# Multiplications of constants between the sums of squares that end seven row stages

## The chip, the cores and the metric

One Trainium2 chip; the program runs on one of its cores. The metric is the device time of one execution in microseconds (us): the median of three runs of the kernel before is 3422.15 us, the lowest 3417.08, the highest 3429.79.

## What is computed

The reference runs two transformer-like blocks over 256 latent and 256 context tokens of width 1024, all in 32-bit floats: a mixer of two gated recurrences, an RWKV mixer, convolutional feed-forward layers, two attention layers, a dense feed-forward layer and a mixture of experts. What matters here stands between those layers: a product with a weight matrix, and then a root-mean-square norm over the 1024 features of each token.

```python
y = act @ w                                             # w: (K * 128) x 1024
def rmsnorm(x, g):
    return x * lax.rsqrt(jnp.mean(x * x, axis=-1) + 1e-6) * g
```

The change adds nothing to this result: what it multiplies is read by nobody.

## The kernel before, in words

Activations lie feature-major: a tensor of 1024 features is 8 chunks of 128 partitions, and each chunk has one column per token (512 columns for both token groups, 256 for the latent ones). The program is a chain of stages. Each stage is one `engines_block`, and all five engines meet at its end (line 206): no engine begins the next stage before the slowest has finished this one.

`row_stage` (L1435) is the stage of "streamed weight rows". It multiplies activations by a weight matrix whose rows come in chunks of 128 (`K` chunks, from DMA). ScalarE cuts each weight chunk into a leading part, VectorE makes the rest, and TensorE adds three products per output chunk (L1478) into eight PSUM banks, one bank for each of the eight output chunks `c`. In the last weight chunk, each bank that is done is signalled (`banks_done`); then VectorE stores it (`store`, L1517), ScalarE squares what was stored (L1499, signal `squares_ready`), and TensorE sums the squares over the partitions with a matrix of ones (`sum_squares`, L1535). VectorE may have more to do after the stores: sums for a later stage's modulation (`m.add`, L1519, which lands on L620).

`sum_squares` cuts the token columns into four quarters and runs them side by side in four 32-column strips of the array, all into bank 0. In 32-bit float each multiplication is two records in the trace, so one chunk is 8 records of 128 columns where the stage holds 512 tokens, and of 64 columns where it holds 256. The name 128*32 in a row is the array shape of these, 128*128 that of a full-width multiplication.

Seven stages of the program go through `row_stage`: two with 512 tokens (stores at L5015 and L2568) and five with 256 (L3438, L2695, and three times L3461). I number them one to seven in their order of time. `gated_stage` (L4858) ends with the same sums but has a loop of its own.

After each of the seven comes `norm_stage` (L935): ScalarE loads a table if it needs one and takes the square root of bank 0 (L978, L991), VectorE inverts it (L1045), and TensorE spreads the result over the partitions (L1032). Where two norms follow each other in one stage, a second L1032 comes later. The next weights are fetched by SP from the start of that stage.

`keep_busy` (L1123) multiplies the constant matrix of ones by constants into a bank that nobody reads then. It exists already at the start of several stages (L1467), at the end of norm stages (L1036), and once per score of the attention stage (L3876), there with the same 256 columns that the change uses.

```python
for _ in range(n):
    core.nc.tensor.matmul(core.bank(bank)[:, cols], st.C("ones"), st.const[:, cols], start=True, stop=True)
```

Of the kernel before, what the change touches and what calls it, by code (L numbers as in the profile page):

```python
# [1122 lines left out]
def keep_busy(core, st, bank, n, cols=slice(0, 512)):  # L1123

    for _ in range(n):
        core.nc.tensor.matmul(core.bank(bank)[:, cols], st.C("ones"), st.const[:, cols], start=True, stop=True)  # L1128
# [306 lines left out]
def row_stage(core, st, g, T, rhs, lo, places, store, squares, squared, sums=(), ops_per_row=1.0, sums_from=0):  # L1435

    nc = core.nc
    K, S = g.chunks, len(places)
    with ExitStack() as ctx, core.engines_block() as block:
        x_hi = core.sb("x_hi", [P, 4, T], ctx=ctx)
        x = XParts(core, K, rhs, x_hi, lo)
        halves = lambda k: (slice(0, 2), slice(2, 4)) if k == 0 else (slice(0, 4),)
        cut, rested, consumed, banks_done, taken = (core.counter(f"{g.key}_{n}") for n in ("cut", "rested", "consumed", "banks_done", "taken"))
        squares_ready = core.counter(f"{g.key}_squares_ready")
        for m in dict.fromkeys(sums):
            m.ring_in(ctx)  # L1450

        @block.sync
        def _(sp):
            for k in range(g.begun, K):
                if k >= g.slots:
                    sp.wait_ge(rested.sem, rested.at(k - g.slots + 2))
                g.load(sp, k)

        if sums:
            @block.gpsimd  # L1460
            def _(pool):
                for m in sums:
                    m.load(pool, "pool")

        @block.tensor
        def _(pe):
            keep_busy(core, st, 7, 1)  # L1467
            for k in range(K):
                x.wait(pe, k)
                pe.wait_ge(rested.sem, rested.at(k + 2 if k else 1))  # L1470
                hi, lo_k = places[k % S]
                for c in range(DC):
                    if k == 0 and c == DC // 2:
                        pe.wait_ge(rested.sem, rested.at(2))
                    w_hi, w_lo = (w[:, c // 2, c % 2 * P:(c % 2 + 1) * P].bitcast(F32R) for w in (hi, lo_k))
                    y_hi, y_lo = (y.bitcast(F32R) for y in x(k))
                    for i, (w, y) in enumerate(((w_hi, y_hi), (w_hi, y_lo), (w_lo, y_hi))):
                        ins = nc.tensor.matmul(core.bank(c)[:, 0:T], w, y, start=k == 0 and i == 0, stop=k == K - 1 and i == 2)  # L1478
                    if k == K - 1:
                        ins.then_inc(banks_done.sem, 1)  # L1480
                if k < K - 1:
                    ins.then_inc(consumed.sem, 1)
            for c in range(DC):
                pe.wait_ge(squares_ready.sem, squares_ready.at(c + 1))
                sum_squares(core, st, squares, c)

        @block.scalar
        def _(act):
            for k in range(K):
                x.cut_chunk(act, k, consumed)  # L1490
                landed = g.landed[k % g.slots]
                act.wait_ge(landed.sem, landed.at(16 * (k // g.slots) + 16))
                if k >= S:
                    act.wait_ge(consumed.sem, consumed.at(k - S + 1))
                for q in halves(k):
                    nc.scalar.activation(places[k % S][0][:, q].bitcast(F32R), g.raw(k)[:, q], ACT.Copy).then_inc(cut.sem, 1)
            for c in range(DC):
                act.wait_ge(taken.sem, taken.at(c + 1))
                nc.scalar.activation(squares[:, c], squared(c), ACT.Square).then_inc(squares_ready.sem, 1)  # L1499

        @block.vector
        def _(dve):
            waiting, done = list(sums), 0
            for k in range(K):
                x.rest_of_chunk(dve, k)
                hi, lo_k = places[k % S]
                for i, q in enumerate(halves(k)):
                    dve.wait_ge(cut.sem, cut.at(k + 2 if k else i + 1))
                    nc.vector.tensor_tensor(lo_k[:, q].bitcast(F32R), g.raw(k)[:, q], hi[:, q], ALU.subtract).then_inc(rested.sem, 1)
                while waiting and done + waiting[0].ops_of(waiting[0].taken) <= (k + 1 - sums_from) * ops_per_row:  # L1510
                    done += waiting[0].ops_of(waiting[0].taken)
                    if sums_from:
                        dve.wait_ge(rested.sem, rested.at(sums_from + 1))
                    waiting.pop(0).add(dve)
            for c in range(DC):
                dve.wait_ge(banks_done.sem, banks_done.at(c + 1))
                store(c, core.bank(c)[:, 0:T]).then_inc(taken.sem, 1)  # L1517
            for m in waiting:
                m.add(dve)  # L1519

        cut.n += K + 1
        rested.n += K + 1
        consumed.n += K - 1
        banks_done.n += DC
        taken.n += DC
        squares_ready.n += DC
        g.settle()
        x.settle()


def sum_squares(core, st, squares, c):

    w = squares.shape[2] // 4
    for g in range(4):
        ins = core.nc.tensor.matmul(core.bank(0)[32 * g:32 * g + 32, 0:w], st.C("ones")[:, 0:32], squares[:, c, g * w:(g + 1) * w], start=c == 0, stop=c == DC - 1)  # L1535
    return ins
# [1027 lines left out]
def ffn_down_stage(core, st, weights, sums):  # L2564

    H0, H1, Y0, Y1 = st.parts.wide
    row_stage(core, st, weights.down, TT, lambda k: weights.h[:, k], lambda k: weights.h_lo[:, k], [H0, st.parts.const, H1, Y0, Y1],
              lambda c, bank: core.nc.vector.tensor_copy(st.Y[:, c], bank), st.H, lambda c: st.Y[:, c], sums=[sums] * (len(sums.items) - sums.taken), ops_per_row=2.5)  # L2568
# [123 lines left out]
def ffn_latent_down_stage(core, st, weights, sums, n_sums):  # L2692
    p = st.parts
    row_stage(core, st, weights.down, LAT, lambda k: weights.h[:, k], lambda k: weights.h_lo[:, k], [p.X_ctx, p.Y_ctx, p.const, p.H_lats],
              lambda c, bank: core.nc.vector.tensor_copy(st.Y[:, c, LATS], bank), st.H[:, :, 0:CTX], lambda c: st.Y[:, c, LATS], sums=[sums] * n_sums)  # L2695
# [728 lines left out]
def rwkv_layer(core, st, scope):  # L3424

    nc, A = core.nc, st.A
    lat = slice(CTX, TT)
    w_o = RowGemm(core, scope, "row", A["rw_w_o"][0], 4, place=[*in_masks(st), st.H[:, 0:4, 0:CTX], st.H[:, 4:8, 0:CTX]])
    with ExitStack() as heads:
        rw = Rwkv(core, st, heads)  # L3430
        rwkv_project(core, st, rw, heads)
        rwkv_scan_stage(core, st, rw)
        rwkv_out_stage(core, st, rw, [w_o])
    sums = ada_sums(core, st, 0).sums_in(scope)
    with ExitStack() as ctx:
        places = [tuple(core.sb(f"out_{n}{i}", [P, 4, 256], ctx=ctx)[:] for n in ("hi", "lo")) for i in range(4)]
        row_stage(core, st, w_o, LAT, lambda k: st.H[:, k, LATS], lambda k: st.parts.H[:, k, LATS], places,
                  lambda c, bank: nc.vector.tensor_copy(st.Y[:, c, LATS], bank), st.X[:, :, 0:CTX], lambda c: st.Y[:, c, LATS], sums=[sums] * 12, ops_per_row=1.5)  # L3438
    return sums
# [1612 lines left out]
```

## Time and profile before

| | |
|---|---|
| median of three runs | 3422.15 us |
| profiled execution, own time | 3412.84 us |
| its span | 3411.0 us |
| TensorE matmul (PE) busy | 3122.6 us (92%) |
| VectorE (DVE) busy | 2435.7 us (71%) |
| ScalarE (ACT) busy | 1834.4 us (54%) |
| GpSimd (POOL) busy | 491.2 us (14%) |

The span runs from the first to the last instruction; the execution's time is 1.84 us more. PE is the matmul side of TensorE and PEld its weight loads, which have rows of their own. Every time in a row is counted from the start of the span. A row of the timeline merges consecutive instructions of one line; its second number runs from the start of the first to the end of the last. A row's x64 counts records. PEclk is the granted share of TensorE's full clock, so 1.00 is 2.4 GHz and 0.50 is 1.2 GHz.

### The profile page before, as it was taken

The page shows a single profiled execution, that of the slowest core. Times are in us where ns is not written, and L with a number is a line of the kernel's source. Part 1 is how long each engine was busy: PE and PEld are TensorE (multiplying, and loading weights), DVE is VectorE, ACT ScalarE, POOL GpSimd, SP SyncE. Part 2 cuts the span into 40 slices and gives each one's busy share as a digit, 9 for nine tenths or more (in the row PEclk, how much of TensorE's full clock was granted, in tenths as well). Part 3 has the DMA queues.
Part 4 walks back from the last instruction along what each step waited for, and adds up shares of the span by engine and source line. Part 5 has one row for each costly group of instructions (what it writes and reads, how often), then busy time and mean ns, then how long its engine had stood idle before and what let it go on. Part 6 is the DMA issues. An engine that isn't in the chain of part 4 may idle for free. (4 is left out here: it accounts for less than half of the span.)

```text
span 3411.0 us, 68419 instructions
## 1 busy us (share of the span) xinstructions
PE 3122.6 (92%) x27432; PEld 2607.4 (76%) x27432; DVE 2435.7 (71%) x3715; ACT 1834.4 (54%) x3101; POOL 491.2 (14%) x502
## 2 busy tenths in 40 slices
PE   5998889999888798879999999998999999999997
PEld 3775456887675687768987898866888988988896
DVE  4867675449675544576876688555799999999996
ACT  2433334223322675435444544664788888888875
POOL 0000004441100221107613111331000000000000
PEclk8999989999999999989989999997999999999998
DMA  6530033437141000037662596601899999999995
GB/s 239 154 105 1 1 113 125 148 108 251 59 141 31 3 5 4 5 131 230 232 209 87 198 377 253 178 26 69 288 364 353 374 360 361 373 356 362 367 359 190
DMA packets 287027, 647.24 MB, mean 190 GB/s; under 512 B 24445, under 2 KB 144361, under 8 KB 286505
## 3 DMA queue, kind: packets, MB, share of 16 engines
q1 hardware_dynamic: 265881, 567.86, 47.1%
q0 software_dynamic: 20160, 73.41, 5.9%
q8 instruction: 191, 3.13, 0.4%
q10 hardware_dynamic: 720, 2.23, 0.2%
q14 instruction: 75, 0.61, 0.1%
HBM read 642.39 MB, written 1.05 MB: 189 GB/s over the span
## 5 line engine op out<-in xcount | busy, mean ns | idle before, releaser
L4827 DVE TENSOR_TENSOR weights_lo<-raw_ring,weights_hi 128x896 fp32r<-128x896 f32 (+1 forms) x376 | 413.4, 1126 | 51.5 <-ACT weights_hi L4780 41.7
L4780 ACT ACTIVATE weights_hi<-raw_ring 128x896 fp32r<-128x896 f32 (+1 forms) x376 | 366.9, 986 | 91.7 <-PE bank_pair L4750 90.5
L4750 PE MATMUL bank_pair<-weights_hi,expert_x_hi 128*128 128x448 f32 x1024 | 295.1, 369 | 5.1 <-DVE weights_lo L4827 5.1
L4750 PE MATMUL bank_pair<-weights_lo,expert_x_hi 128*128 128x448 f32 x1024 | 292.8, 367 | 0.0
L4750 PE MATMUL bank_pair<-weights_hi,expert_x_lo 128*128 128x448 f32 x1024 | 292.8, 367 | 0.0
L4827 DVE TENSOR_TENSOR weights_lo<-H,weights_hi 128x896 fp32r<-128x896 f32 (+1 forms) x240 | 264.8, 1134 | 23.6 <-ACT weights_hi L4780 14.5
L4780 ACT ACTIVATE weights_hi<-H 128x896 fp32r<-128x896 f32 (+1 forms) x240 | 236.8, 990 | 68.8 <-PE bank_pair L4750 68.8
L2663 DVE SCALAR_TENSOR_TENSOR conv<-bank_pair,vec,conv 128x189 f32<-128x189 f32 (+3 forms) x396 | 138.6, 430 | 142.3 <-ACT conv L2623 142.3
L4750 PEld LDWEIGHTS bank_pair<-weights_hi,expert_x_hi 128*128 128x128 f32 x1024 | 190.1, 189 | 21.7 <-issue 5.0
L4750 PEld LDWEIGHTS bank_pair<-weights_lo,expert_x_hi 128*128 128x128 f32 x1024 | 192.9, 188 | 16.8
L4750 PEld LDWEIGHTS bank_pair<-weights_hi,expert_x_lo 128*128 128x128 f32 x1024 | 192.9, 188 | 16.7
L1105 POOL TENSOR_SCALAR Y<-H,vec 128x256 f32<-128x256 f32 x2 | 1.8, 917 | 1048.9 <-DVE H L1076 1048.9
L1339 PE MATMUL bank_pair<-Y_parts,const_parts 128*128 128x256 f32 (+1 forms) x592 | 145.0, 329 | 1.6 <-DVE H_parts L1384 1.6
L4750 PE MATMUL bank_pair<-weights_hi,hidden_hi 128*128 128x512 f32 x448 | 138.8, 391 | 0.0
L4750 PE MATMUL bank_pair<-weights_hi,hidden_lo 128*128 128x512 f32 x448 | 138.2, 390 | 0.0
L4750 PE MATMUL bank_pair<-weights_lo,hidden_hi 128*128 128x512 f32 x448 | 138.1, 389 | 0.0
L4827 DVE TENSOR_TENSOR weights_lo<-const,weights_hi 128x896 fp32r<-128x896 f32 (+1 forms) x120 | 133.3, 1133 | 2.7 <-ACT weights_hi L4780 0.2
L4780 ACT ACTIVATE weights_hi<-const 128x896 fp32r<-128x896 f32 (+1 forms) x120 | 119.0, 991 | 26.1 <-PE bank_pair L4750 25.1
L620 DVE SCALAR_TENSOR_TENSOR mod_sums_ada<-mod_ring_ada,act,mod_sums_ada 128x1024 f32<-128x1024 f32 x84 | 118.1, 1411 | 5.2 <-DMA mod_ring_ada<-in_w_ada 5.2
L1339 PEld LDWEIGHTS bank_pair<-Y_parts,const_parts 128*128 128x128 f32 x592 | 100.6, 188 | 13.4 <-DVE const_parts L1319 2.4
L1128 PE MATMUL bank_pair<-const 128*128 128x512 f32 (+1 forms) x144 | 80.4, 671 | 29.7 <-PEq L206 29.7
L4750 PEld LDWEIGHTS bank_pair<-weights_lo,hidden_hi 128*128 128x128 f32 x448 | 84.1, 188 | 17.7
(828 smaller groups left out, 8472.2 us busy)
## 6 DMA issues: line engine op xcount, KB each, us to landing
raw_ring<-in_moe_w_gate SPq DMA_DIRECT2D x72, 896.0 KB, 6.7
raw_ring<-in_moe_w_up SPq DMA_DIRECT2D x64, 896.0 KB, 7.2
ring_up<-in_ffn_w_up SPq DMA_DIRECT2D x110, 512.0 KB, 4.3
raw_ring<-in_moe_w_down SPq DMA_DIRECT2D x48, 1024.0 KB, 7.5
mod_ring_ada<-in_w_ada POOLq DMA_DIRECT2D x84, 512.0 KB, 6.3
H<-in_moe_w_up SPq DMA_DIRECT2D x48, 896.0 KB, 7.1
ring_down<-in_ffn_w_down SPq DMA_DIRECT2D x66, 512.0 KB, 6.0
H<-in_moe_w_down SPq DMA_DIRECT2D x32, 1024.0 KB, 7.3
```

The source lines that it names most:

```text
L620: ins = self.core.nc.vector.scalar_tensor_tensor(total, tile, scale, total, ALU.mult, ALU.add)
L1105: nc.gpsimd.tensor_scalar(job.dst(q)[:, h], work[j][:, q, h], job.scale(q, h), None, ALU.mult)
L1128: core.nc.tensor.matmul(core.bank(bank)[:, cols], st.C("ones"), st.const[:, cols], start=True, stop=True)
L1339: ins = self.core.nc.tensor.matmul(self.bank(it, o)[:, 0:T], w, y, start=s == self.begin[o] and k == 0 and a == 0, stop=s == self.end[o] a ...
L2663: ins = nc.vector.scalar_tensor_tensor(out, shifted, tap(w, 2 * it + o), out, ALU.mult, ALU.add)
L4750: ins = nc.tensor.matmul(banks[half][:, 0:b - a], x, w[:, a:b], start=start and i == 0, stop=stop and i == 2)
L4780: nc.scalar.activation(hi[:, u % CUTS, 0:n].bitcast(F32R), raw_part(u), ACT.Copy).then_inc(cut.sem, 1)
L4827: nc.vector.tensor_tensor(lo[:, u % CUTS, 0:n].bitcast(F32R), raw_part(u)[:, 0:n], hi[:, u % CUTS, 0:n], ALU.subtract).then_inc(parted.sem, 1)
```

## The change

After the sum of squares of every output chunk but the first, TensorE multiplies the ones by 256 columns of constants into the right half of bank 1: seven more multiplications in each row stage, the last of them after the last sum. Bank 1 holds output chunk 1, which has been stored and squared before that point; with 256 tokens its right half isn't used at all.

```diff
             for c in range(DC):
                 pe.wait_ge(squares_ready.sem, squares_ready.at(c + 1))
                 sum_squares(core, st, squares, c)
+                if c:
+                    keep_busy(core, st, 1, 1, slice(256, 512))
```

## Rows read from the trace of the kernel before

**Rows 1.** Timeline, end of stage one: start us, us, engine, line, out<-in, count.
```profile
503.05 2.71 ACT L1499 ACTIVATE Y<-H 128x512 f32<-128x512 f32 x4
504.29 1.69 PEld L1535 LDWEIGHTS bank_pair<-Y,const 128*32 128x32 f32 x64 [0.36 <-issue]
504.29 1.95 PE L1535 MATMUL bank_pair<-Y,const 128*32 128x128 f32 x64
506.54 1.28 ACT L978 ACT_TABLE_LOAD   x1 [0.78 <-PEq L206]
```

**Rows 2.** Timeline, end of stage five.
```profile
1915.05 1.68 PE L1535 MATMUL bank_pair<-H,const 128*32 128x64 f32 x64
1917.03 1.28 ACT L978 ACT_TABLE_LOAD   x1 [0.66 <-DVEq L206]
```

**Rows 3.** Timeline, end of stage three.
```profile
1534.50 2.73 ACT L1499 ACTIVATE X<-Y 128x256 f32<-128x256 f32 x8 [7.82 <-DVE Y L3438]
1535.04 2.57 PE L1535 MATMUL bank_pair<-X,const 128*32 128x64 f32 x64
```

**Rows 4.** Timeline, end of stage four.
```profile
1753.89 0.84 PEld L1535 LDWEIGHTS bank_pair<-H,const 128*32 128x32 f32 x56
1754.35 2.47 DVE L620 SCALAR_TENSOR_TENSOR mod_sums_ada<-mod_ring_ada,act,mod_sums_ada 128x1024 f32<-128x1024 f32 x2
1757.10 1.28 ACT L978 ACT_TABLE_LOAD   x1 [2.22 <-PEq L206]
```

**Rows 5.** Timeline, end of stage six.
```profile
2127.06 1.69 PE L1535 MATMUL bank_pair<-H,const 128*32 128x64 f32 x64
2127.84 2.48 DVE L620 SCALAR_TENSOR_TENSOR mod_sums_kv_ada<-mod_ring_kv_ada,act,mod_sums_kv_ada 128x1024 f32<-128x1024 f32 x2
```

**Rows 6.** Timeline, TensorE alone, in an attention stage that has keep_busy.
```profile
1861.54 0.49 PE L3879 MATMUL bank_pair<-kd,q 64*128 64x128 f32 x4
1861.96 0.70 PE L1128 MATMUL bank_pair<-const 128*128 128x256 f32 x2
1862.59 0.49 PE L3879 MATMUL bank_pair<-kd,q 64*128 64x128 f32 x4
```

**Rows 7.** Timeline, TensorE alone, strips followed by a full-width multiplication.
```profile
1480.33 0.64 PE L3352 MATMUL bank_pair<-square,const 128*32 128x256 f32 x8 [0.73 <-ACT square L3379]
1480.89 0.92 PE L3358 MATMUL bank_pair<-rw_gate_hidden,rw_kk 128*128 128x256 f32 x3
```

**Rows 8.** Windows over that attention stage: from:to us, each engine's busy us, PEclk.
```profile
1861.20:1888.00 26.80, 26.20 (x202) 15.45 (x201) 18.25 (x48) 22.95 (x92) 13.18 (x16) 1.00 0.05 21
```

**Rows 9.** Windows over the seven norm stages that follow the row stages.
```profile
core 0: us, PE busy (x) PEld busy (x) DVE busy (x) ACT busy (x) POOL busy (x), PEclk, DMA share, GB/s
506.50:530.00 23.50, 15.93 (x103) 8.30 (x104) 15.86 (x35) 10.94 (x19) 7.44 (x7) 0.64 0.28 90
911.80:929.00 17.20, 12.87 (x140) 8.12 (x141) 11.61 (x29) 8.65 (x16) 6.25 (x4) 0.90 0.01 2
1537.80:1554.00 16.20, 10.10 (x86) 6.01 (x86) 9.36 (x19) 6.35 (x13) 4.01 (x4) 0.58 0.42 131
1757.00:1779.00 22.00, 18.24 (x134) 10.76 (x134) 10.62 (x23) 9.24 (x19) 5.21 (x5) 0.61 0.35 86
1917.00:1926.00 9.00, 6.34 (x14) 3.38 (x14) 3.98 (x8) 4.75 (x9) 1.53 (x3) 0.62 0.72 235
2130.50:2151.50 21.00, 18.37 (x81) 9.67 (x82) 7.74 (x22) 9.28 (x21) 4.31 (x5) 0.66 0.98 313
2346.70:2383.00 36.30, 23.14 (x87) 19.53 (x88) 21.23 (x75) 8.20 (x15) 1.09 (x2) 0.53 0.24 85
```

**Rows 10.** Timeline, norm stages after stages one and two: start, and second spread.
```profile
911.87 1.28 ACT L978 ACT_TABLE_LOAD   x1 [0.78 <-PEq L206]
...
523.35 1.43 PE L1032 MATMUL bank_pair<-norm_root,const 128*128 128x128 f32 x5 [1.47 <-DVE norm_root L1045]
...
928.50 1.16 PE L1032 MATMUL bank_pair<-norm_root,const 128*128 128x128 f32 x8 [1.48 <-DVE norm_root L1045]
```

## The prediction

> **What bounds the kernel now.** The change touches only the ends of seven stages, so the page's totals (TensorE busy for 92% of the span) don't decide; what decides is who is last to reach the meeting of all engines there. I read the timeline around each of the seven ends first, then looked for places where the same multiplication already runs, then asked for the granted clock of the norm stages behind.
>
> At the end of stage one the sums of squares begin at 504.29 us and take 1.95 us as one merged row without a pause, up to 506.24; ScalarE's last squares, 503.05 + 2.71 = 505.76, are done half a microsecond earlier, and the next stage's first work, a table load, begins 0.30 us after TensorE's last sum [rows 1]. So TensorE is last there. The end of stage two has the same rows with the same durations, so one stands for both. In stage five TensorE sums from 1915.05 to 1916.73 and the next stage begins at 1917.03, again 0.30 us later [rows 2]; the row names VectorE's sequencer as releaser, but only because all engines meet there. Stage seven repeats stage five. Stage three ends with TensorE too, at 1535.04 + 2.57 = 1537.61, paced by ScalarE's eight squares, one per 0.33 us [rows 3]. Stages four and six end otherwise: VectorE still adds modulation sums until 1754.35 + 2.47 = 1756.82 and 2127.84 + 2.48 = 2130.32, and the next stage begins 0.28 us after the first of these [rows 4, 5].
>
> So in five of the seven ends any work added to TensorE is on the path at once, and in two it has a cover: in stage six TensorE's sums end at 2127.06 + 1.69 = 2128.75, 1.6 us ahead of VectorE [rows 5], and stage four looks the same.
>
> **The change part by part.** It removes nothing and moves nothing. It adds 7 multiplications in each of 7 stages, 49 in all, which is 98 records, and no wait: bank 1 has been emptied before.
>
> *One added multiplication.* The attention stage has exactly this one, L1128 with 256 columns, between multiplications of another array shape. It begins at 1861.96, and what comes behind it begins at 1862.59: 0.63 us of TensorE, in which nothing else ran [rows 6].
>
> *The sum before it.* At present the chunks of stage one follow each other every 1.69 / 8 = 0.21 us [rows 1], those of 64 columns every 0.84 / 7 = 0.12 us where their squares are ready (56 weight loads are seven chunks) [rows 4]. Followed by a full-width multiplication they get longer. The nearest row is L3352: eight records in the same four strips with 256 columns, from 1480.33 to the full-width L3358 at 1480.89, 0.56 us [rows 7]. The columns alone are twice those of stage one's chunk, 2 x 0.21 = 0.42; the other 0.14 us is for starting in the new shape and leaving it. A chunk of stage one then takes 0.21 + 0.14 = 0.35 and one of 256 tokens 0.12 + 0.14 = 0.26.
>
> *The bounds of both.* From below: only the columns cost. The added multiplication is 256 columns in two records, as many as one L3352 chunk has in its two passes, so 0.42 us, and the sums stay at 0.21 and 0.12. From above: a short chunk costs what L3879's costs ahead of a keep_busy, 1861.54 to 1861.96, 0.42 us for 128 columns [rows 6], which is 0.07 more than I take, 49 x 0.07 = 3.4 us in all. I take the values of the rows with the change's own shapes, 0.63, 0.35 and 0.26.
>
> *The rule that weighs against this.* The Trainium skill's page "TensorE: Matmul & The Clock Gate", section "Step-by-step: what each phase is for", says that the next weights are loaded into the array while the present multiplication runs; the page "TensorEngine Tiling (Array Packing)", section "Key Properties", says that a change of the tiling mode drains TensorE first. By the first alone the price would be the lower bound, 14 us in all (the second rival below); by the second that bound can't hold, and the 0.63 and 0.14 us of the two places in this trace agree with it.
>
> *Stages one and two.* The second chunk begins at 504.29 + 0.21 = 504.50. Seven rounds of 0.35 + 0.63 = 0.98 us end at 511.36, and the last record is drained 0.07 us later (the L1128 row is 0.70 long, its successor starts after 0.63): 511.43 against 506.24, that is 5.2 us longer, twice: 10.4 us. No square is waited for, as the last is ready at 505.76.
>
> *Stages five and seven.* The second chunk begins at 1915.05 + 0.14 = 1915.19; seven rounds of 0.26 + 0.63 = 0.89 us and 0.07 end at 1921.49, against 1916.73: 4.8 us, twice: 9.6 us. The rounds are longer than the squares' spacing (about 0.4 us), so no wait for squares hides any of them.
>
> *Stage three.* The second squares are ready about 1535.3; 6.30 us later is 1541.6, against 1537.61: 4.0 us.
>
> *Stages four and six.* 1753.89 + 0.14 + 6.30 = 1760.33 against VectorE's 1756.82: 3.5 us. 2127.06 + 6.44 = 2133.50 against 2130.32: 3.2 us. TensorE replaces VectorE as the last here; VectorE's cover hides what is missing to the other stages.
>
> Sum: 10.4 + 9.6 + 4.0 + 3.5 + 3.2 = 30.7 us. Every later stage starts later by its part, and nothing takes it back, since the next stage's loads and table load begin only after the meeting. SP's and POOL's queues get no new work.
>
> *What the clock may give back.* Up to the stage ends TensorE's clock is at 2.4 GHz; behind them, with TensorE idle for some 3 us (506.24 to the first spread), it falls to 1.2 GHz for much of the norm stages: granted 0.53 to 0.66 of full in six of seven, 0.90 in the one behind stage two [rows 9]. The change keeps TensorE working up to the meeting, but the idle stretch behind it (table load, root, reciprocal) stays as it is. And the clock is worth little there: the norm stages behind stages one and two have the same two norms over 512 tokens, one at 0.64 and one at 0.90, and from the table load to the second spread they take 523.35 - 506.54 = 16.81 and 928.50 - 911.87 = 16.63 us [rows 1, 10]. TensorE waits for the other engines in them. So 0.26 of the clock was worth 0.2 us. From below this is 0; from above, if all seven ran at full clock, some 0.3 us for each and the first multiplications of the next stage, 5 us in all. I take 1.5 us.
>
> 30.7 - 1.5 = 29 us. The profiled execution took 3412.84 us and would take 3442. It lies 9.3 us under the median of the runs and 4.2 us under the lowest; the stages' sum doesn't hang on that, so I add it to the median: 3422.15 + 29 = 3451 us, 0.85% slower.
>
> **The rivals.**
>
> *The price is columns only.* If weight loads and shape changes hide behind the sums, a round is 0.42 + 0.21 = 0.63 us with 512 tokens and 0.54 with 256. Stages one and two: 504.50 + 4.4 + 0.07 = 508.97, 2.7 us each; five and seven: 1915.19 + 3.78 + 0.07 = 1919.04, 2.3 us each; three 1.5, four 1.1, six 0.8. Together 13.4 us, 3436 us, within what a measurement of this kernel can't tell from no change (0.5%, 17.1 us). For it: the records of L1128 overlap in the trace. Against: the successor's start in rows 6, and the same loss at L3352. 0.12.
>
> *The clock pays for it.* Place: the norm stages and what follows. The seven stretches hold 145.2 us; at the granted shares they spent 2 x (1 - share) of it at 1.2 GHz, 16.9 + 3.4 + 13.6 + 17.2 + 6.8 + 14.3 + 34.1 = 106 us [rows 9]. If the added work held 2.4 GHz through all of it and TensorE were the bound throughout, 53 us would come back, and the time would be 3422 + 31 - 53 = 3400 us, faster. It decides from 31 of the 53 us on, that is where 58% of the low time is TensorE's own. For it: TensorE does stand at 1.2 GHz there. Against: 16.81 against 16.63 us, and the idle stretch that the change leaves. 0.03.
>
> *The clock falls inside the ends.* With the sums spread between pauses the clock could drop to 1.2 GHz before the meeting; the columns of a round (0.63 or 0.54) then take twice as long, 7 x 0.6 = 4.2 us per stage; in half of the stages 15 us more: 3466 us. Against: the attention stage alternates the same way and its granted clock is 1.00 for 26.8 us [rows 8]. 0.05.
>
> *The multiplications don't run* or cost nothing, as nobody reads them: 3422. The trace has the 64 records of the attention stages' identical ones, so they run. 0.01.
>
> **How the numbers follow.** The forecast holds 0.79, with a range of its own of 3443 to 3459 (3.4 us above for the upper bound of the chunk, 5 below for the clock, and some 4 us either way for the median of other runs). The range of 8 in 10 reaches down to the first rival: 3434 to 3460. Slower by over 0.5% means over 3439.3: the forecast without its lowest end, 0.77, and the clock falling, 0.05, make 0.82; within 0.5%: 0.12, 0.01 and 0.02 of the forecast's low end, 0.15; faster: 0.03.
>
> **What would show it.** 98 more records of L1128 with 256 columns, each pair followed by the next sum after 0.63 us; in stage one the table load at 7.4 to 7.5 us after the first sum instead of 2.25; in stages four and six TensorE, not VectorE, as the last; granted clock of the seven norm stages not higher by more than a few hundredths on the whole. Wrong would be: rounds of 0.63 us instead of 0.98 (the price is columns), a TensorE that waits for squares between rounds, or norm stages that get shorter by more than a microsecond each.

## The result and the profile after

The change makes the kernel slower: a median of 3447.65 us (3440.26 to 3454.34, six runs) against 3423.84 us of the kernel before (3416.96 to 3429.79, six runs beside them). The ratio is 1.0074 with a 95% interval of 1.0058 to 1.009, in time +23.8 us by the medians and 19.9 to 30.8 us by the interval. The forecast was 29 us. Every execution compared in this document ran in the fast state but one of E4b (3949.68 us at a granted clock of 0.734, left out of the comparisons); a run of a single execution can't be put in either state.

The page after, its span and the engines' busy time, share and instructions:

```profile
span 3445.7 us, 68615 instructions
PE 3156.3 (92%) x27530; PEld 2618.5 (76%) x27530; DVE 2436.9 (71%) x3715; ACT 1835.3 (53%) x3101; POOL 491.2 (14%) x502
```

The lines after that answer to [rows 1], the end of stage one on the timeline (start, length, engine, line, tiles, count). This part of the file has moved down by two lines, so the sums are at L1537 now.

```profile
508.67 0.64 PE L1537 MATMUL bank_pair<-Y,const 128*32 128x128 f32 x16
509.24 0.70 PE L1128 MATMUL bank_pair<-const 128*128 128x256 f32 x2
509.87 0.43 PE L1537 MATMUL bank_pair<-Y,const 128*32 128x128 f32 x8
510.22 0.70 PE L1128 MATMUL bank_pair<-const 128*128 128x256 f32 x2
510.85 0.42 PE L1537 MATMUL bank_pair<-Y,const 128*32 128x128 f32 x8
...
515.15 0.70 PE L1128 MATMUL bank_pair<-const 128*128 128x256 f32 x2
516.11 1.28 ACT L978 ACT_TABLE_LOAD   x1 [5.98 <-PEq L206]
```

L1128 has 98 records more than before, of 256 columns. What was one row of 64 records in [rows 1] now alternates: a chunk of sums, 509.87 to 510.22, 0.35 us; an added multiplication, 510.22 to 510.85, 0.63 us; 0.98 us in all. The table load of the next stage stands 7.44 us behind the first sum, where it stood 2.25 us behind. ScalarE has been waiting for 5.98 us by then.

The end of stage five on TensorE's timeline answers to [rows 2]:

```profile
1943.36 0.43 PE L1537 MATMUL bank_pair<-H,const 128*32 128x64 f32 x16
1943.72 0.70 PE L1128 MATMUL bank_pair<-const 128*128 128x256 f32 x2
1944.35 0.32 PE L1537 MATMUL bank_pair<-H,const 128*32 128x64 f32 x8
1944.59 0.70 PE L1128 MATMUL bank_pair<-const 128*128 128x256 f32 x2
...
1948.99 0.70 PE L1128 MATMUL bank_pair<-const 128*128 128x256 f32 x2
1952.28 1.10 PE L1032 MATMUL bank_pair<-norm_root,const 128*128 128x64 f32 x8 [2.60 <-DVE norm_root L1045]
```

A chunk of 64 columns takes 0.24 us here (1944.35 to 1944.59). The last line is the norm stage's spread, and it holds the surprise: 1.10 us for eight records. In the kernel before it took 1.97 us, after the same idle time:

```profile
1919.36 1.97 PE L1032 MATMUL bank_pair<-norm_root,const 128*128 128x64 f32 x8 [2.63 <-DVE norm_root L1045]
```

At the end of stage six TensorE, not VectorE, is now last [rows 5]; the table load behind it comes 0.26 us after the last added multiplication (2163.33 + 0.70 = 2164.03):

```profile
2163.33 0.70 PE L1128 MATMUL bank_pair<-const 128*128 128x256 f32 x2
2164.29 1.28 ACT L978 ACT_TABLE_LOAD   x1 [5.27 <-PEq L206]
```

From the first sum to the meeting of the engines (the event at which they pass line 206), and from there to the meeting that ends the norm stage, in us, before and after:

| stage | first sum to meeting | longer by | forecast | norm stage behind |
|---|---|---|---|---|
| one | 2.12 → 7.32 | 5.20 | 5.2 | 25.48 → 24.57 |
| two | 2.12 → 7.32 | 5.20 | 5.2 | 24.38 → 24.40 |
| three | 2.73 → 6.62 | 3.89 | 4.0 | 15.09 → 15.17 |
| four | 3.08 → 6.47 | 3.39 | 3.5 | 20.70 → 20.70 |
| five | 1.85 → 6.47 | 4.62 | 4.8 | 8.09 → 7.00 |
| six | 3.42 → 6.47 | 3.05 | 3.2 | 17.63 → 16.59 |
| seven | 1.86 → 6.47 | 4.61 | 4.8 | 8.09 → 7.00 |
| sum | | 30.0 | 30.7 | −4.0 |

Ends and norm stages together make +26.0 us, inside the interval. The two profiled executions lie 34.6 us apart. The remainder is chiefly in two stages that the change doesn't touch, 3.0 us in the one that begins at 249.3 us after, and 5.2 us in the one that begins at 1145.6 us; how far such a stage varies by itself was measured too (below).

### The profile page after: what moved, and what is told of

Its sections match the earlier page's. It is cut to its first block and busy times, and to the rows that moved or that the text cites. A ratio compares the mean times of both kernels' runs of the same rounds, so it can differ in the third digit from the quotient of the medians.

```text
span 3445.7 us, 68615 instructions
## 1 busy us (share of the span) xinstructions
PE 3156.3 (92%) x27530; PEld 2618.5 (76%) x27530; DVE 2436.9 (71%) x3715; ACT 1835.3 (53%) x3101; POOL 491.2 (14%) x502
## 5 line engine op out<-in xcount | busy, mean ns | idle before, releaser
L1128 PE MATMUL bank_pair<-const 128*128 128x256 f32 (+1 forms) x242 | 113.6, 569 | 31.7 <-PEq L206 31.7
```

## The experiments

**E1, E2, E3: what is a round of 0.98 us made of?** My theory was the forecast's: 0.65 us of columns, and 0.33 us for leaving the strips' array shape, loading the first weights of the new one with nothing running, and coming back. The rival was that 0.98 us is simply what a multiplication costs.

E1 does the same columns inside the strips' own shape, four multiplications of 32 columns of ones beside each other:

```diff
                 sum_squares(core, st, squares, c)
+                if c:
+                    for g in range(4):
+                        nc.tensor.matmul(core.bank(1)[32 * g:32 * g + 32, 256:512], st.C("ones")[:, 0:32], st.const[:, 256:512], start=True, stop=True)
```

> The added multiplication keeps its place and its 256 columns, but runs in the four 32-column strips of the sums, so the array shape never changes and the weight loads are short. Theory (the price is the columns plus shape change and unhidden weight load): a round is 0.21 + 0.43 = 0.64 us with 512 tokens instead of 0.98; from the first sum to the last record about 4.9 us in stages one and two (7.18 with the change, 1.95 before) and about 4.2 us in stages five and seven (6.33 and 1.68). Over all about +13 to +14 us less the 4 us that the clock gave with the change: 3433 us. Rival (any interleaved work breaks the run of sums, whatever its shape): 7.2 and 6.3 us as with the change, 3448 us.

Timeline of the end of stage one, TensorE and the next table load (sums at L1538, the added work at L1488):

```profile
512.60 0.64 PE L1538 MATMUL bank_pair<-Y,const 128*32 128x128 f32 x16
513.06 0.61 PE L1488 MATMUL bank_pair<-const 128*32 128x256 f32 x8
513.49 0.40 PE L1538 MATMUL bank_pair<-Y,const 128*32 128x128 f32 x8
513.71 0.61 PE L1488 MATMUL bank_pair<-const 128*32 128x256 f32 x8
...
517.86 1.28 ACT L978 ACT_TABLE_LOAD   x1 [3.80 <-PEq L206]
```

A round is 513.06 to 513.71, 0.65 us. From the first sum to the last record it is 4.97 and 4.98 us in stages one and two, 4.27 in three, 4.12 in the other four. The number of columns is that of the change, so a third of its round is the change of shape. The time was 3429.06 us against 3423.51, ratio 1.0019 (1.0007 to 1.0031), some 4 us less than the 3433 expected.

E2 leaves the columns as they are and puts all seven multiplications behind the last sum, with one change of shape per stage end:

```diff
                 sum_squares(core, st, squares, c)
+            keep_busy(core, st, 1, 7, slice(256, 512))
```

> The same seven full-width multiplications stand in one run behind the last sum. Theory (shape change is paid per alternation, and between multiplications of one shape the next weights load behind the running one): one shape change, 0.14 us, one first weight load, 0.11, and 7 x 0.43 = 3.0 us behind the sums: 1.95 + 3.3 + 0.1 = 5.3 us in stages one and two, 1.7 + 3.4 = 5.1 in five and seven, 6.0 in three. In all about 22 us before what the clock gives back, 3442 us. Rival (each weight load of 128 columns stands in the open, 0.11 us for each of 14 records): 1.5 us more per stage, 6.9 and 6.6 us, no better than 3449.

The same view of E2 (sums at L1536):

```profile
508.98 1.95 PE L1536 MATMUL bank_pair<-Y,const 128*32 128x128 f32 x64
510.86 3.29 PE L1128 MATMUL bank_pair<-const 128*128 128x256 f32 x14
514.41 1.28 ACT L978 ACT_TABLE_LOAD   x1 [3.97 <-PEq L206]
```

Fourteen records take 3.29 us, about 0.22 us from one to the next, which is their columns alone; their weight loads cost nothing beside them. That agrees with the Trainium skill ("TensorE: Matmul & The Clock Gate", "Step-by-step: what each phase is for"), by which the next weights load while the present multiplication runs. First sum to meeting was 5.31 us in stages one and two, 5.93 in three, 4.71 in four and 5.03 to 5.05 in the others; the ends are 19.2 us longer in all, where about 22 had been expected. The time was 3440.12 us, ratio 1.0052 (1.0037 to 1.0067).

E3 doubles each added multiplication (`n` = 2 in place of 1 in the call that the change adds).

> Two multiplications at each place instead of one. Theory: the second one is in the same shape and costs its columns alone, 0.43 us: 7 x 0.43 = 3.0 us more per stage than the change has, 10.2 us in stages one and two and 9.3 in the others, 21 us in all. Rival (each costs its whole 0.77 us): 5.4 us more per stage, 12.6 and 11.7, 38 us in all.

The same view of E3:

```profile
507.89 1.13 PE L1128 MATMUL bank_pair<-const 128*128 128x256 f32 x4
508.95 0.43 PE L1537 MATMUL bank_pair<-Y,const 128*32 128x128 f32 x8
...
517.78 1.28 ACT L978 ACT_TABLE_LOAD   x1 [9.00 <-PEq L206]
```

The second one costs 0.43 us where the first costs 0.63 (the pair takes 507.89 to 508.95, 1.06 us). Every stage end is 3.02 or 3.09 us longer than the change's, 7 x 0.43 = 3.0. One execution took 3463.82 us. All three agree: a multiplication is worth its columns, and what the change pays beside them, seven times per stage, is going to another shape and back. How the 0.33 us divide between emptying the array, the first weight load that nothing hides, and the way back is not separated.

**C1, C2, C3: what of the norm stages is chance?** A norm stage that gets 1.1 us shorter could be luck of one execution. So the kernel before was profiled twice more and the changed one once more, unaltered.

> The kernel before, profiled a second time, to tell what the change did to the clock from what differs between executions. Theory (the norm stages behind stages five, six and seven got shorter in the changed kernel because TensorE came to the meeting at work): they take 8.09, 17.63 and 8.09 us again, within 0.1, at a granted clock of 0.6 to 0.65. Rival (where the clock falls is a matter of chance between executions): some of them take 7.0 us here without any change, and stages far from the change differ by several us.

> The kernel before a third time, with the same two expectations: 8.09 us behind stages five and seven if the change made the difference, now 8.09 and now 7.0 if it is chance.

> The changed kernel a second time. From the first sum of squares to the last record the seven ends take 7.18, 7.18, 6.48, 6.33, 6.33, 6.33 and 6.33 us again, within 0.1. Theory on the clock: the norm stages behind five and seven take 7.0 us again. Rival (chance): 8.09 in one of them.

The norm stage behind stage five, windows from meeting to meeting (us, busy time of the engines, granted clock, DMA share and rate). The kernel before, first profile:

```profile
1916.90:1925.00 8.10, 5.49 (x12) 2.88 (x12) 3.77 (x7) 3.87 (x7) 1.09 (x2) 0.62 0.80 260
```

The same window of C1, the kernel before again:

```profile
1920.00:1928.10 8.10, 5.49 (x12) 2.88 (x12) 3.77 (x7) 3.87 (x7) 1.09 (x2) 0.63 0.83 259
```

The changed kernel, first profile:

```profile
1949.80:1956.80 7.00, 4.05 (x12) 1.73 (x12) 3.77 (x7) 3.87 (x7) 1.09 (x2) 0.79 0.85 265
```

C3, the changed kernel again:

```profile
1953.10:1960.10 7.00, 4.02 (x12) 1.72 (x12) 3.77 (x7) 3.87 (x7) 1.09 (x2) 0.79 0.84 269
```

The reader is to see PE busy and the clock: the same 12 records, 5.49 us at 0.62 and 4.05 us at 0.79, while every other engine is busy for the same time. The windows of the two first profiles can be cut finer, to see where the clock falls. Before, where TensorE's last sum ends at 1916.73:

```profile
1916.70:1918.00 1.30, 0.04 (x4) 0.00 (x0) 0.00 (x0) 0.97 (x1) 0.00 (x0) 1.00 0.06 13
1918.00:1919.30 1.30, 0.00 (x0) 0.00 (x0) 0.54 (x1) 0.71 (x3) 0.00 (x0) 0.80 0.57 159
1919.30:1921.30 2.00, 1.94 (x9) 1.94 (x10) 0.01 (x1) 0.00 (x0) 0.00 (x0) 0.50 1.08 378
```

After, where its last multiplication ends at 1949.69:

```profile
1949.70:1951.00 1.30, 0.00 (x0) 0.00 (x0) 0.00 (x0) 1.06 (x1) 0.00 (x0) 1.00 0.03 4
1951.00:1952.20 1.20, 0.00 (x0) 0.00 (x0) 0.53 (x1) 0.63 (x3) 0.00 (x0) 1.00 0.77 148
1952.20:1953.40 1.20, 1.12 (x9) 1.12 (x10) 0.03 (x1) 0.00 (x0) 0.00 (x0) 1.00 1.07 379
1953.40:1956.80 3.40, 2.94 (x4) 0.61 (x3) 3.22 (x6) 2.18 (x4) 1.09 (x2) 0.57 1.10 358
```

TensorE idles for the same 2.6 us in both. Before, the clock falls to 1.2 GHz inside that stretch, and the spread runs at 1.2 GHz. After, it falls only behind the spread. What TensorE did ahead of the idle stretch differs: 1.68 us of strips before, 6.33 us of strips and full-width multiplications by turns after. That alone doesn't decide it, though. Behind four, too, the changed kernel comes from 6.33 us of such rounds through an idle stretch of 2.60 us, and there the spread is at 1.2 GHz in both profiles (1.97 us). And E1, with 4.12 us of strips and an idle stretch of 2.63 us behind four, five and seven alike, has its spread at 2.4 GHz behind four, at 1.2 GHz behind five (1.97 us), and in between behind seven; its rows behind four and seven:

```profile
1781.36 1.10 PE L1032 MATMUL bank_pair<-norm_root,const 128*128 128x64 f32 x8 [2.63 <-DVE norm_root L1045]
...
2370.06 1.32 PE L1032 MATMUL bank_pair<-norm_root,const 128*128 128x64 f32 x8 [2.63 <-DVE norm_root L1045]
```

So the runs show in which places the change moved the fall of the clock, not what decides the moment of it.

Over all profiles (three of before, two of the change): behind stages five and seven 8.09 us always before and 7.00 always after, behind one 25.48 and then 24.57 and 24.56, and in six the first spread comes 4.53 us and then 3.27 and 3.28 us behind the meeting. Those gains came in every profile and are put down to the change. Behind four it is 20.70, 23.46, 20.70 before and 20.70, 23.47 after: chance. So is the length of six as a whole (17.63 to 17.74 before; 16.59 and 18.89 after). The stages that the change leaves alone differ as well between executions of one kernel: the one that begins at 247.9 us before took 185.82, 185.81 and 190.68 us, the one that begins at 1128.3 took 343.87, 341.25 and 340.62; of the change C3 has 190.60 and 341.44. So a difference of 5 us between two profiled executions says nothing until the stage that holds it is named.

**E4: the clock without the price.** If the clock is worth something, multiplications in a wait that TensorE has anyway should bring it for nothing. E4 is the kernel before, with the same 256-column multiplications in the norm stage, between the meeting and the first spread, where TensorE waits for the inverted root: 6 behind stages one and two, 2 behind three, 5 behind four, five and seven, none behind six.

```diff
+                if j == 0 and fill:
+                    keep_busy(core, st, 5, fill, slice(256, 512))
                 pe.wait_ge(inverted.sem, inverted.at(j + 1))
```

> The kernel before, without the change's multiplications; instead TensorE multiplies the same 256 columns of constants into bank 5 while it waits for the inverted root in the norm stage behind: 6 times behind stages one and two, 2 behind three, 5 behind four, five and seven, none behind six. This is the clock alone. Theory (the clock is worth little there): granted clock behind these stages well above the 0.57 to 0.67 of before; the stages behind five and seven about 1.1 us shorter, behind one and four 0.5 to 1, behind two and three 0 to 0.5, in all 3 to 5 us: 3419 us, ratio 0.999. Rival (the low clock holds the norm stages): half of the low time comes back, 20 us or more, 3404 us or less. Second rival (the fill delays the spread): up to 1 us slower per stage.

E4 on TensorE's timeline, behind stage four and behind stage five:

```profile
1762.83 3.91 PE L1130 MATMUL bank_pair<-const 128*128 128x256 f32 x10 [1.89 <-PEq L206]
...
1922.27 2.40 PE L1130 MATMUL bank_pair<-const 128*128 128x256 f32 x10 [0.33 <-PEq L206]
1924.57 1.10 PE L1034 MATMUL bank_pair<-norm_root,const 128*128 128x64 f32 x8
```

E4's windows over the feed-forward stage that follows the norm stage behind stage one, and over the norm stage behind five:

```profile
536.20:789.80 253.60, 250.43 (x1058) 200.49 (x1058) 117.30 (x269) 78.43 (x98) 101.49 (x42) 0.99 0.38 125
...
1922.10:1929.10 7.00, 5.18 (x22) 3.39 (x22) 3.77 (x7) 3.87 (x7) 1.09 (x2) 1.00 0.84 261
```

Behind five the fill runs at 2.4 GHz, is done in time, and the whole stage is at 1.00. Behind four TensorE has been idle for 1.89 us first; the clock falls at the fill's third record, the ten records take 3.91 us instead of 2.40, and the spread comes 3.86 us behind the meeting, 1.4 us late. And the feed-forward stage behind stage one takes 253.67 us, where before it took 250.97 in every profile. Even so the kernel is faster, and by more than the 3 to 5 us expected: 3415.6 us against 3423.51, ratio 0.9972 (0.9961 to 0.9984), and once more in E4b, the same kernel on the same chip, 3411.61 against 3421.55, ratio 0.9972 (0.996 to 0.9984).

> The fill of the fourth run again, to compare it on one chip with the three that follow. Theory (the clock held in the norm stages is worth 3 to 9 us): ratio to the kernel before 0.9975 to 0.9990. Rival (the first ratio, 0.9972, was the chip's): 1.000 with an interval that holds 1.

**E5: cover the idle time ahead of four.** E4, and three of the multiplications behind the last sum of stages four and six, where VectorE is last anyway.

```diff
                 sum_squares(core, st, squares, c)
+            keep_busy(core, st, 1, fill, slice(256, 512))
```

> The fill in the norm stages of the fourth run, and besides three of the same multiplications behind the last sum of stages four and six, where TensorE otherwise waits for VectorE's last 1.5 us: they end before VectorE does and cost nothing. Theory (TensorE kept at work through the waits keeps its clock, and the first spread then runs at 2.4 GHz): the two ends stay at 3.08 and 3.42 us to the meeting; the spread behind stage four comes 2.46 us behind the meeting instead of 3.86, that of stage six 3.3 instead of 4.53; against the fill alone 2 to 3 us less, 3413 us, ratio to the kernel before 0.9965. Rival (the clock falls in other places whatever is done here): no difference to the fill alone, 0.997.

The end of stage four and the norm stage behind it, TensorE:

```profile
1755.30 1.56 PE L1130 MATMUL bank_pair<-const 128*128 128x256 f32 x6
1757.26 2.40 PE L1130 MATMUL bank_pair<-const 128*128 128x256 f32 x10 [0.39 <-PEq L206]
1759.56 1.10 PE L1034 MATMUL bank_pair<-norm_root,const 128*128 128x64 f32 x8
```

The ends stay at 3.08 and 3.42 us, so the cover costs nothing. The spread behind six comes 3.27 us behind the meeting instead of 4.09, in E5 and its repeat against E4 and E4b. Behind four the fill takes 2.40 us again and the spread is back at 2.46 us, but that is not shown to be the cover's doing, as E4b has the same without it, after the same idle 1.89 us as E4:

```profile
1767.01 2.40 PE L1130 MATMUL bank_pair<-const 128*128 128x256 f32 x10 [1.89 <-PEq L206]
```

The time doesn't show a gain: ratio 0.9989 (0.9977 to 1.0001) on one chip, and, repeated beside E4b on another, 0.9976 (0.9964 to 0.9989). The expected gain of E5 over E4 is not shown.

> Fill and cover again, on the same chip as the fill alone. Theory: stages four and six gain 2 to 3 us more, ratio 0.9965 to 0.9985, below the fill alone. Rival: no difference between the two, as what is gained in one norm stage is lost in a stage behind it.

**E6, E7: why is the next stage 2.7 us longer?** The rows behind stage one in the repeat of E5, from the end of the norm stage on:

```profile
531.83 4.51 PE L1130 MATMUL bank_pair<-const 128*128 128x512 f32 x8
538.67 1.10 PE L1130 MATMUL bank_pair<-const 128*128 128x512 f32 x2 [2.33 <-PEq L206]
541.35 0.77 PE L1341 MATMUL bank_pair<-Y_parts,const_parts 128*128 128x512 f32 x1 [1.58 <-DVE H_parts L1386]
```

and in the kernel before:

```profile
525.22 5.76 PE L1128 MATMUL bank_pair<-const 128*128 128x512 f32 x8
532.05 1.10 PE L1128 MATMUL bank_pair<-const 128*128 128x512 f32 x2 [1.08 <-PEq L206]
```

The multiplications that keep TensorE busy at the end of that norm stage run faster at 2.4 GHz, 4.51 us instead of 5.76, so they end earlier and leave 2.33 us of idle time instead of 1.08. My theory: the clock then falls, and the feed-forward stage begins at the low level (its first multiplication takes 0.77 us). E7 lengthens that busy work by two multiplications (`keep_busy(core, st, 5, jobs[-1].items // 2 + more)` with `more` = 2 behind stage one), E6 leaves out the fill behind one and three instead. Both start from E5.

> Fill and cover, without the fill behind stages one and three. With the fill behind stage one the norm stage was 0.92 us shorter but the feed-forward stage behind it took 253.66 us instead of 250.98. Theory (the clock falls later instead: the constants that end the norm stage ran at 2.4 GHz, were done 1.2 us earlier, and left TensorE idle for longer ahead of the next stage): without that fill the norm stage takes 25.48 us and the next one 250.98 again, 1.8 us better than with it; in all 1 to 2 us better than fill and cover. Rival (that stage's length has another cause): 253.7 us here too.

> Fill and cover, and two more multiplications of 512 columns at the end of the norm stage behind stage one, so that TensorE works until shortly before the engines meet there. Theory (the idle stretch ahead of the next stage is what puts the clock down): norm stage 24.56 us, next stage 250.98 instead of 253.66; 2.7 us better than fill and cover. Rival: 253.7 us again.

E7, the same stretch of the timeline:

```profile
526.58 6.23 PE L1130 MATMUL bank_pair<-const 128*128 128x512 f32 x12
533.42 1.10 PE L1130 MATMUL bank_pair<-const 128*128 128x512 f32 x2 [0.61 <-PEq L206]
536.11 0.48 PE L1341 MATMUL bank_pair<-Y_parts,const_parts 128*128 128x512 f32 x1 [1.59 <-DVE H_parts L1386]
```

and its window over the feed-forward stage:

```profile
533.30:784.20 250.90, 247.74 (x1058) 198.45 (x1058) 117.28 (x269) 78.48 (x98) 101.34 (x42) 1.00 0.38 126
```

The idle stretch is 0.61 us, the first multiplication takes 0.48 us, and the stage is back at 250.97 us with the norm stage still at 24.56. In E6 both are those of the kernel before, 25.48 and 250.98. All fourteen profiles agree: in eight the idle stretch is 0.61 to 1.53 us and the stage takes 250.97 or 250.98 us; in six it is 2.32 to 2.67 us and the stage takes 253.4 to 253.7, and these include E1 and E2, which have no fill (2.54 and 2.67 us; 253.48 and 253.37). So the cause is settled. The totals are 3411.61 us for E6, ratio 0.9968 (0.9954 to 0.9982), and 3409.67 us for E7, ratio 0.9966 (0.9952 to 0.9981). E4b, E5's repeat, E6 and E7 can't be told from each other, so the gains of 1 to 2.7 us expected between them are not shown in the time; but each is faster than the kernel before on this chip, and all the more than the changed one.

## Why the prediction came out as it did

*The added multiplication and the chunk ahead of it.* Forecast 0.63, 0.35 and 0.26 us, measured 0.63, 0.35 and 0.24. The rows of the attention stage and of L3352 [rows 6, 7] stood for the new place. E1 shows which of the two rules that the prediction weighed holds where: within one shape the round is 0.65 us, its columns alone; between shapes 0.33 us come on top. That agrees with the Trainium skill ("TensorEngine Tiling (Array Packing)", "Key Properties"), by which a change of tiling mode drains TensorE.

*The seven ends.* 30.0 us against 30.7. No square was waited for between rounds, TensorE is last in all seven, and the cover in four and six was worth what it was put at. The rival "the price is columns only" had 13.4 us; E1, where that is the price, has ends that are 14.7 us longer in its trace, so the rival's sum was sound and its premise wrong (it is the rival to which the prediction's paragraph on the two rules points as the second; it stands first).

*The clock: here a step failed.* The prediction said that the idle stretch behind the meeting "stays as it is" and put the give-back at 1.5 us. The stretch did stay, 2.60 us against 2.63; the conclusion that the clock falls in it as before did not follow. Behind five, six and seven the granted shares of 0.62, 0.61 and 0.64 (from meeting to meeting; the last window of [rows 9] runs 28 us past that) became 0.79 each, and 0.79, 0.80 and 1.00 in C3. "Not higher by more than a few hundredths" was wrong in these three of seven stages. The norm stages behind five and seven got 1.09 us shorter in both profiles and the one behind one 0.91, of which the first two are what the text had named as a sign against it. Why the clock outlasts the stretch there and not behind four stays open. The comparison of 16.81 with 16.63 us that argued for 0.2 us [rows 10] ended at the second spread, which waits for VectorE; it left out what TensorE does behind it, and it compared stages of 512 tokens, while behind five and seven TensorE's spread and the multiplications after it ended the stage (the last row of them in the kernel before is 1921.12 + 3.73 = 1924.85, with the meeting at 1925.0). At 2.4 GHz other engines end it: it is 7.00 us at a clock of 0.79 and still 7.00 at 1.00 in E4.

*The size of that term.* 4.0 us in the norm stages of the first two profiles, of which 3.1 us (behind one, five and seven) stand in C3 too. Against the whole time it is 30.0 − 23.8 = 6.2 us by the medians and 30.0 − 25.3 = 4.7 us by the ratio (0.0074 x 3423.84 = 25.3), with an interval of −0.8 to 10.1 us. The upper bound of 5 us was too low for what the clock can give on this chip: E4, in which it comes for nothing, gives 0.0028 x 3423.5 = 9.6 us, 5.5 to 13.4 by its interval, and that with stage six left out and 2.7 us lost in the feed-forward stage. (On the other chip E5's first run gives 0.0011 x 3414.94 = 3.8 us, not clear of zero.) One place that the bound had too small is the first multiplications of the next stage. The router stage behind seven's norm stage begins with 32 that took 6.96 or 6.97 us at 1.2 GHz in all three profiles of the kernel before, and 5.05 and 4.20 us in E4 and E4b; the whole stage went from 18.94 us to 17.03 and 16.17, where the changed kernel has 18.94 and 18.30. In E1 14.7 us of longer ends cost 6.5 us (2.4 to 10.6). Where the difference came back there is not shown: in its one trace the norm stage behind five is as before (0.64, 8.09 us), but the one behind four takes 16.47 us (20.70 to 23.46 before), the one behind seven 7.21 and the router stage 16.52, against 2.5 us more in the feed-forward stage.

*Two small differences that the forecast lacks.* The stage that ends with stage six's sums got longer by 1.7 us only (72.0 to 72.1 us in all profiles of before, 73.7 in both of the change), although its end got longer by 3.05. And the stage ahead of the one at 1145.6 us got longer by 2.1 us (60.9 to 61.0 before, 63.1 after, clock 0.93 and 0.89). They nearly cancel, and neither is shown to be the change's, as one and the same kernel takes such lengths by turns: the first of these stages took 70.58 us in E4 and 73.49 in E4b, the second 61.00 in E5 and 63.42 in its repeat.

*The other rivals.* "The clock pays for it": right in kind, at a fifth or less of the 31 us that it needed. "The clock falls inside the ends": the granted clock is 1.00 in all seven ends. "They don't run": they do.

So the time fell inside the range and near the forecast because the large term was read from rows of the same shapes; the small one, the clock, was put three to four times too low, which made the forecast of +29 us some 4 to 5 us too slow.

## What to carry to other kernels

Work that only keeps an engine at its clock belongs in a wait that the engine has anyway and that ends later than the work, and in one piece: here 49 of the same multiplications cost 0.74% between the sums, on the path, and 29 of them brought 0.28% behind the meeting. Price a short instruction between others of another array shape by a row where the same two shapes alternate, since here a third of a round was the changes. When a clock rises in one place, look at what then ends earlier, and at how long the engine idles behind it.

## What the runs showed of the hardware

- A full-width 32-bit multiplication of 256 columns between strips costs 0.63 us and makes the chunk ahead of it 0.14 us longer (0.12 with 64 columns); the same columns in the strips' shape cost 0.43, a second one behind the first 0.43.
- Behind stage five, 2.6 us after TensorE's last multiplication, the clock was down to 1.2 GHz at the spread in all three profiles of the kernel before and in E1, and still at 2.4 GHz in both of the change and in E2. Behind stage four, after the same idle time, it was at 1.2 GHz in both profiles of the change and at 2.4 GHz in E1. What decides it is not shown.
- One fill, started after 1.89 us without work in two executions of one kernel, took 3.91 us in E4, as the clock fell at its third record, and 2.40 us in E4b, where it did not fall.
- Busy work of a fixed count ends earlier at the higher clock: 1.25 us less of it left 1.25 us more of idle time (2.33 instead of 1.08), and in the next stage the first products ran at 1.2 GHz and it took 2.7 us longer.
